# Weight blocks of the memory values and of the last down projection get places outside the ring of slots

## The diff under test

The value blocks leave the ring: they load into four places in `RH`, two for each pair of blocks, from the moment when the last `bg` product is done. Values 0 and 1 are made behind column block 1 and values 2 and 3 behind column block 2; none is made behind column block 0. Values 2 load when values 0 are done, values 3 when values 1 are done. The two down blocks of group 10 load into `MKV` once the attention is over, ahead of the last gate block in GpSimd's order; those of group 9 stay in the ring.

```diff
@@ -77,7 +77,7 @@
 SIGS_DMA = (
     "d_setup d_idb d_cst d_mask d_rot d_rotp d_mem d_srp d_sr0 d_sr1 d_sr2 d_so0 d_so1 d_so2 d_mst0 d_mst1 d_mvo d_sc d_scp d_scs "
     "d_x0 d_x1 d_w0 d_w1 d_w2 d_w3 d_c0 d_c1 d_c2 d_c3 d_m4 d_g d_y0 d_y1 "
-    "d_xa0 d_xa1 d_xa2 d_xa3 d_xa4 d_xb0 d_xb1 d_xb2 d_xb3"
+    "d_xa0 d_xa1 d_xa2 d_xa3 d_xa4 d_xb0 d_xb1 d_xb2 d_xb3 d_v0 d_v1 d_v2 d_v3"
 ).split()
 
 
@@ -235,6 +235,8 @@
     k.onp = oof[:, 1280:2304]
     k.hmT = oof.bitcast(BF16)[:, 0:4096].rearrange("p (k t) -> p k t", k=KC)
     k.hT = k.RH[:, :].rearrange("p (k t) -> p k t", k=KC)
+    k.vslot = [k.RH[:, 4096 * i:4096 * i + 4096].rearrange("p (a b) -> p a b", a=8) for i in range(4)]
+    k.dlast = [k.MKV[:, i, :].rearrange("p (a b) -> p a b", a=4) for i in range(2)]
     k.hprevT = k.RA[:, 0:KC * TP].rearrange("p (k t) -> p k t", k=KC)
     k.catT = k.RA[:, :].rearrange("p (k t) -> p k t", k=KC)
     k.xres = k.RX[:, :].rearrange("p (t d) -> p t d", t=NT)
@@ -289,11 +291,7 @@
         if i > 0:
             k.wbg.append(w.std(k.w_in, CBG + 256 * i))
         k.wmk.append(w.std(k.w_mk, 512 * i + 256))
-    k.wmixo, k.wmv = [], []
-    for cb in range(4):
-        k.wmixo.append([w.half(k.w_mix_out, kh, cb) for kh in range(2)])
-        for i in ((cb,) if cb < 2 else (2, 3) if cb == 2 else ()):
-            k.wmv.append([w.half(k.w_mv, kh, i) for kh in range(2)])
+    k.wmixo = [[w.half(k.w_mix_out, kh, cb) for kh in range(2)] for cb in range(4)]
     k.wxq, k.wxo = [], []
 
     def xq_blocks(hd):
@@ -314,7 +312,6 @@
             k.wup[g].append(w.std(k.w_up, 512 * g + 256 * j))
         if g > 0:
             k.wdown.append([w.down(k.w_down, g - 1, j) for j in range(2)])
-    k.wdown.append([w.down(k.w_down, NG - 1, j) for j in range(2)])
 
 
 def psf(k, bank, n=512, off=0):
@@ -635,17 +632,16 @@
 
 
 def pe_mem_values(k, pe, cb):
-    S, W = k.S, k.W
-    for j in k.wmv[cb]:
-        pe.wait_ge(*W.landed(j))
+    S = k.S
+    s0 = 2 * (cb % 2)
+    for kh in range(2):
+        pe.wait_ge(*S["d_v%d" % (s0 + kh)].at("mv", cb))
     for t in range(2):
         if cb > 0:
             pe.wait_ge(*S["a_mm"].at("v", cb - 1, t))
         for kc in range(KC):
-            ins = pe.matmul(psf(k, 4 + t), k.hmT[:, kc, 128 * t:128 * t + 128], W.tile(k.wmv[cb][kc // 8])[:, kc % 8, :], start=kc == 0, stop=kc == KC - 1)
+            ins = pe.matmul(psf(k, 4 + t), k.hmT[:, kc, 128 * t:128 * t + 128], k.vslot[s0 + kc // 8][:, kc % 8, :], start=kc == 0, stop=kc == KC - 1)
         ins.then_inc(*S["p_mm"].tick("v", cb, t))
-    for j in k.wmv[cb]:
-        k.used[j] = ("p_mm", ("v", cb, 1))
 
 
 TBX = [(0, 512), (512, 512), (1024, 130)]
@@ -720,9 +716,9 @@
                 pe_norm(k, pe, n0 + t - LAG)
         for j in blks[cb]:
             k.used[j] = ("p_op", (st, cb, NT - 1))
-        if cb == 0:
-            pe.wait_ge(*S["v_bg"].at(3, 1))
-        for i in ((cb,) if cb < 2 else (2, 3) if cb == 2 else ()):
+        for i in ((), (0, 1), (2, 3), ())[cb]:
+            if i == 0:
+                pe.wait_ge(*S["v_bg"].at(3, 1))
             pe_mem_values(k, pe, i)
 
 
@@ -984,9 +980,9 @@
             k.used[ju] = ("p_proj", ("up", i))
         if 0 < g < NG - 1:
             pe_down(k, pe, g - 1, 4 * g + 3)
-    for jd in (k.wdown[NG - 2], k.wdown[NG - 1]):
-        for j in jd:
-            pe.wait_ge(*W.landed(j))
+    for i in range(2):
+        pe.wait_ge(*W.landed(k.wdown[NG - 2][i]))
+        pe.wait_ge(*S["d_v%d" % i].at("down"))
     pe.wait_ge(*S["v_dn"].at(NG - 3, NT - 1, 3))
     pe.wait_ge(*S["v_hid"].at(4 * NG - 1, 2))
     for t in range(NT):
@@ -996,8 +992,9 @@
                 pe.wait_ge(*S["v_dn"].at(NG - 1, t - 2, cb))
             for i in range(8):
                 g, k_ = NG - 2 + i // 4, i % 4
+                w = W.tile(k.wdown[g][cb // 2]) if i < 4 else k.dlast[cb // 2]
                 ins = pe.matmul(psf(k, b), k.hid[:, g % 2, k_, 128 * t:128 * t + 128],
-                                W.tile(k.wdown[g][cb // 2])[:, k_, 512 * (cb % 2):512 * (cb % 2) + 512], start=i == 0, stop=i == 7)
+                                w[:, k_, 512 * (cb % 2):512 * (cb % 2) + 512], start=i == 0, stop=i == 7)
             ins.then_inc(*S["p_dn"].tick(NG - 1, t, cb))
 
 
@@ -1886,7 +1883,21 @@
         src = k.ck if i < 8 else k.cv
         pool.dma_start(out=k.ring[:, n % 4, :], in_=src[hd, i % 8]).then_inc(*S["d_c%d" % (n % 4)].tick(n))
 
-    weights(0, k.wxo[0][0])
+    def values(cb):
+        for kh in range(2):
+            i = 2 * (cb % 2) + kh
+            pool.dma_start(out=k.RH[:, 4096 * i:4096 * i + 4096], in_=k.w_mv[2 * cb + kh]).then_inc(*S["d_v%d" % i].tick("mv", cb))
+
+    weights(0, k.wmixo[2][0])
+    pool.wait_ge(*S["p_proj"].at("bg", 3, 1))
+    values(0)
+    values(1)
+    weights(k.wmixo[2][0], k.wxq[0])
+    pool.wait_ge(*S["p_mm"].at("v", 0, 1))
+    values(2)
+    pool.wait_ge(*S["p_mm"].at("v", 1, 1))
+    values(3)
+    weights(k.wxq[0], k.wxo[0][0])
     pool.wait_ge(*S["p_op"].at(0, 3, NT - 1))
     for n in range(4):
         cache(n)
@@ -1901,7 +1912,11 @@
         while done + 2 < len(k.W.blocks) and k.freed[done - NSLOT] <= step:
             weights(done, done + 1)
             done += 1
-    weights(done, len(k.W.blocks))
+    weights(done, k.wgate[NG - 1][0])
+    pool.wait_ge(*S["p_pv"].at(15, 1))
+    for i in range(2):
+        pool.dma_start(out=k.MKV[:, i, :], in_=k.w_down[2 * (NG - 1) + i]).then_inc(*S["d_v%d" % i].tick("down"))
+    weights(k.wgate[NG - 1][0], len(k.W.blocks))
 
 
 
```

## The program it belongs to

```python
def mixer_sublayer(x, pos, s0, conv_buf, ln_g, w_in, conv_w, gn_g, w_out):
    ...
    mix = jnp.concatenate([ret_out, conv_out], axis=-1) @ w_out      # (T, 2048) @ (2048, 2048)
    return x + mix, s_new, new_buf

def memory_kv(mem, ln_mem_g, w_mk, w_mv):
    B, N, _ = mem.shape                                              # N = 256 memory tokens
    hm = rmsnorm(mem, ln_mem_g)
    mk = (hm @ w_mk).reshape(B, N, XA_HEADS, XA_DIM)
    mv = (hm @ w_mv).reshape(B, N, XA_HEADS, XA_DIM)
    return mk, mv

def ffn_sublayer(x, ln_g, w_gate, w_up, w_down):
    h = rmsnorm(x, ln_g)                                             # hidden width 5632 = 11 groups of 512
    return x + (jax.nn.silu(h @ w_gate) * (h @ w_up)) @ w_down
```

## The kernel as it stood

| what | value |
|---|---|
| median of the runs | 2418.6 us |
| the profiled execution | 2419.99 us, span 2417.9 us |
| spans of the 8 cores | 2397.9 to 2417.9 us |
| granted TensorE clock, mean of each core | 0.966 to 0.970 |
| TensorE matmuls busy (PE) | 2205.6 us, 91% of the span |
| VectorE busy (DVE) | 867.3 us, 36% |
| ScalarE busy (ACT) | 504.3 us, 21% |
| software DMA queue (weights and caches) | 174.11 MB, 41.7% of 16 engines |
| VectorE's wait for the residual (RX<-xs) in the output stage | 5.4 us, once |

### Its profile

How to read it: one execution, slowest core, us unless ns; L and a number is a source line. 1 busy time by engine, 2 the same in 40 slices (tenths; PEclk the granted TensorE clock), 3 DMA queues, 4 the chain that set the end, 5 groups by cost and what they waited for, 6 DMA issues and landing times.

```text
span 2417.9 us, 33166 instructions; the slowest of 8 cores (2397.9 to 2417.9 us)
## 1 busy us (share of the span) xinstructions
PE 2205.6 (91%) x13014; PEld 1129.4 (47%) x13265; DVE 867.3 (36%) x1309; ACT 504.3 (21%) x962; POOL 105.4 (4%) x203
## 2 busy tenths in 40 slices
PE   2999997777999887999999899999999999999988
PEld 1444554444555433554454454544544445445443
DVE  1333674443332111523437304143242241340416
ACT  2442455554000001432134200000000000000002
POOL 0000000000000000011111000000000000000000
PEclk9999998888999988999999999999999999999989
DMA  8324134443856756579898333334333333333333
GB/s 204 118 89 86 36 79 114 105 104 99 179 104 108 166 100 105 96 125 157 146 172 153 55 68 70 55 68 82 59 70 70 70 70 68 62 64 68 62 79 157
DMA packets 44841, 238.31 MB, mean 99 GB/s; under 512 B 5300, under 2 KB 8084, under 8 KB 22932
## 3 DMA queue, kind: packets, MB, share of 16 engines
q0 software_dynamic: 28656, 174.11, 41.7%
q1 hardware_dynamic: 16036, 62.09, 7.7%
HBM read 389.69 MB, written 20.59 MB: 170 GB/s over the span
## 4 chain that ended last, share of the span: by engine, by line
PE 81%; DMA 6%; ACT 5%; issue 4%; DVE 3%; SPq 0%; DVEq 0%; POOL 0%; ACTq 0%; POOLq 0%
PE PS L346 40%; PE PS L1026 12%; PE PS L797 5%; PE PS L413 4%; PE PS L715 4%; PE PS L776 3%; PE PS L393 3%; PE PS L999 3%; DMA SL<-w_mix_out 2%; DMA RX<-xprev 1%; DMA RA<-cv 1%; PE PS L632 1%; PE PS L356 1%; ACT oo L1180 1%; ACT RA L1166 1%
## 5 line engine op out<-in xcount | busy, mean ns | idle before, releaser
L346 PE MATMUL PS<-RH,SL 128*128 128x512 bf16 (+2 forms) x5504 | 921.2, 325 | 8.9 <-DVE RA L1608 2.0
L346 PEld LDWEIGHTS PS<-RH,SL 128*128 128x128 bf16 x5616 | 474.9, 98 | 452.1 <-issue 5.2
L1815 DVE TENSOR_TENSOR RA<-RA,PS 128x512 bf16<-128x512 f32 x132 | 65.3, 550 | 624.7 <-PE PS L346 623.7
L1026 PE MATMUL PS<-SL,RA 128*128 128x512 bf16 x1270 | 280.9, 379 | 2.2 <-DVE RA L1815 0.3
L1835 DVE TENSOR_TENSOR RX<-RX,PS 128x512 f32<-128x512 f32 x360 | 246.0, 687 | 85.0 <-PE PS L1026 52.2
L1387 ACT ACTIVATE RA<-PS 128x512 f32<-128x512 f32 x132 | 55.4, 492 | 907.2 <-PE PS L346 900.3
L1026 PEld LDWEIGHTS PS<-SL,RA 128*128 128x128 bf16 x1296 | 125.7, 98 | 154.7 <-issue 4.9
L715 PE MATMUL PS<-SL,RA 128*128 128x512 bf16 x564 | 132.1, 394 | 19.3 <-DMA SL<-w_mix_out 18.6
L393 PE MATMUL PS<-RH,SL 128*128 128x512 bf16 (+2 forms) x790 | 144.4, 338 | 3.8 <-issue 2.6
L797 PE MATMUL PS<-SL,RA 128*128 128x512 bf16 x555 | 127.8, 383 | 1.6 <-issue 0.6
L1764 DVE TENSOR_TENSOR RX<-RX,PS 128x512 f32<-128x512 f32 x144 | 96.8, 686 | 50.5 <-PE PS L797 49.9
(11 more groups left out here) (188 smaller groups left out, 1567.4 us busy)
## 6 DMA issues: line engine op xcount, KB each, us to landing
SL<-w_in POOLq DMA_DIRECT2D x24, 1024.0 KB, 11.2
SL<-w_gate POOLq DMA_DIRECT2D x22, 1024.0 KB, 8.2
SL<-w_up POOLq DMA_DIRECT2D x22, 1024.0 KB, 8.3
SL<-w_down POOLq DMA_DIRECT2D x22, 1024.0 KB, 8.3
RA<-ck POOLq DMA_DIRECT2D x32, 512.0 KB, 8.8
RA<-cv POOLq DMA_DIRECT2D x32, 512.0 KB, 11.9
RX<-xp SPq DMA_DIRECT2D x13, 1024.0 KB, 5.5
RX<-xprev SPq DMA_DIRECT2D x8, 1024.0 KB, 9.8
```

What stands on the lines that cost most here:

```text
L346: ins = pe.matmul(psf(k, b0 + i, n), w[:, kc, 128 * c:128 * c + 128], src[:, kc, t0:t0 + n], start=kc == 0, stop=kc == KC - 1)
L1026: ins = pe.matmul(psf(k, down_bank(n)), k.hid[:, g % 2, k_, 128 * t:128 * t + 128], w[:, k_, co:co + 512], start=k_ == 0, stop=k_ == 3)
L1815: dve.tensor_tensor(out=k.hid[:, g % 2, i % 4, t0:t0 + n], in0=k.gsb[:, t0:t0 + n], in1=psf(k, bank, n), op=ALU.mult).then_inc(*S["v_hid"] ...
```

## Expected

TensorE was taken as the bound, broken by waits for weight blocks: 30.7 + 4.5 + 9.8 = 45 us could go, less 4 us for late loads, net 41 us: 2419 - 41 = 2378 us, range 2367 to 2393.

## Timing with the edit

The edit saved 0.71% of the run time.

The changed kernel takes 2402.34 us (median of 11 runs) against 2422.04 us (median of 10) in the same session; the ratio is 0.9929, with a 95% interval of 0.9917 to 0.994. By the ratio that is 17 us less, where 41 us had been forecast. (Some executions of any kernel here are disturbed and much longer; the ratios leave them out, the medians don't.)

The account below looks back on a forecast made before the run.

Parts of the forecast that it names:

- 41 us had been forecast: Whole kernel: net gain after taking 4 us off the 45 us that could go, 2419 - 41 = 2378 us.
- 18.6 + 12.1 us of waits for weight blocks: Mixer's output stage: TensorE's waits for weight blocks at L715 (18.6 us) and L645 (12.1 us), all on its path.
- 9.8 us wait for the last down blocks: End of the kernel: the last down blocks wait 9.8 us for slots that the last projections free; counted as removable.
- 4 us for a late last value block or a late residual tile: Output stage: 4 us taken off the gain, as residual loads share the engines with thirteen blocks that must land.
- VectorE already waited 5.4 us: Output stage, kernel before: VectorE's wait for the residual's own loads, given as a reason for taking 4 us off.
- The prediction's way to a slower kernel: Output stage: value loads hold up residual tiles and output blocks, some 12 us four times; 2427 us. Slower by over 2%: 0.02.
- 8 to 9.5 us: From 796 to about 919 us: landing time per block when thirteen blocks follow one another, some 105 to 123 us.
- 4 to 5 us to slower matmuls after waits: Output stage: TensorE runs slower right after waits (31 value matmuls, 8 output matmuls), some 4 to 5 us more to gain.
- the pace of the first 141: Output stage: the first 141 output matmuls took 31.03 us, a pace at which 8 would take about 1.9 us.
- the 45 us that had been taken for the most: Whole kernel: the most that could go, 30.7 + 4.5 + 9.8 = 45 us, all on TensorE's path.

Follow-up runs that it names:

- this second part of the change alone: The kernel before, with only the last two down blocks loading into the memory of keys and values; one usable time, 2411.13 us, no ratio.

## Review

### Why the prediction was wrong

**The main cause.** The forecast was 2378 us (2367 to 2393) and the time was 2402. The two sets of waits that the change was to remove did go. In the mixer's output stage one new wait of 29.5 us (core 5, the slowest) took the place of waits for weight blocks that were 22.7 us on that core and 30.7 us on core 0, the slowest before. Four weight blocks of the memory values (value blocks) are now issued in one burst when the last convolution product is done. The burst falls on small stores, of which the last takes 25.1 us instead of 10.9, and on the residual tiles that may load only after them: the loads of the first column block take 26.8 and 30.5 us instead of 4.8 and 6.2. VectorE waited 39.9 us for the tiles and TensorE 29.5 us for VectorE. With the value blocks held until the first residual tiles had landed, and nothing else changed, TensorE's wait was 0.9 us and the kernel took 2372.1 us, ratio 0.9807 against 0.9929: 29.5 us less, give or take 6 by the two intervals.

**What was right: the waits for weight blocks.** The prediction took 18.6 + 12.1 us of waits for weight blocks in the output stage as lying on TensorE's path and removable. In the changed kernel none is left on any core.

**What was right: the end.** It took the 9.8 us wait for the last down blocks as gained. A 1.8 us wait for VectorE remained, and faster matmuls made up for it: from the start of the last separate down product to the end core 0 needed 2417.9 - 2268.0 = 149.9 us before and 2390.3 - 2251.2 = 139.1 us after, 10.8 us less. The last stage alone, behind the wait, took 76.7 us before and 73.8 us after, at a mean granted clock of 0.90 and 0.95. On core 5 the end was 10.0 us shorter. With this second part of the change alone the same 1.8 us wait was left; its one usable time, 2411.13 us, doesn't settle what it is worth.

**The step that failed.** "I take off 4 us for a late last value block or a late residual tile" named the late residual tile and sized it seven times too small: the wait measured 29.5 us. The sum saw that residual loads and weights share the DMA engines, and that VectorE already waited 5.4 us. It priced this as shared bandwidth over the stage and left out the chain that made the cost: the loads can't be issued before small stores have landed, and the last stores were issued in the same microsecond as the burst. The two delays, 14 us on the store and 24 us on the load behind it, follow one another, and only 10.4 us of slack stand against them (39.9 - 29.5). That took 25.5 us more than allowed for out of the 41 us. With one of the two delays gone the wait was small. With only two value blocks in the burst the store still took 24.0 us, but the first loads only 6.1 and 9.1 us, and TensorE waited 7.2 us at most. With the burst held until the stores had landed, TensorE waited 0.9 us on seven cores and 12.4 us on one. The prediction's way to a slower kernel had the burst hold up residual tiles and output blocks "by some 12 us four times" (48 less 41 is 7 us, where it says 8); the delay came once, at 29.5 us, on the residual alone.

**A weight block was priced too high.** The prediction gave each block 8 to 9.5 us, from a stretch in which two blocks were under way. With the value blocks held back, the DMA engines had no idle time from 830 to 860 us (a busy share of 1.02) and moved 187 GB/s, or one block of 1.05 MB in 5.6 us. All blocks were in time, and no wait for a block was seen.

**The clock was priced too low.** The prediction gave 4 to 5 us to slower matmuls after waits, from two places only (eight matmuls at the pace of the first 141 take 1.8 us, not 1.9; that matters little). Before, on core 0, the output matmuls of column blocks 1 and 2 took 2.52 + 31.45 and 3.57 + 32.24 us against 31.03 for those of block 0, and the products of all four value columns 30.97 us against 27.96 in the changed kernel: 2.9 + 4.8 + 3.0 = 10.7 us. The granted clock shows it. Of the kernel before, core 0, then of the kernel with the value blocks held back, core 1 (length, PE busy, granted clock, DMA share, GB/s):

```profile
830.00:860.00 30.00, 21.23 (x86) 0.83 0.84 145
840.00:842.00 2.00, 0.00 (x0) 0.50 0.95 167
846.00:848.00 2.00, 2.00 (x6) 0.50 1.03 168
850.00:852.00 2.00, 1.95 (x10) 1.00 0.89 143
```

```profile
830.00:860.00 30.00, 29.39 (x137) 1.00 1.02 187
```

TensorE waited 3.84 us from 833.4 us and 4.88 us from 839.8 us. In the second wait the clock was at 0.50, its lower level, and the first matmuls behind it still ran at that (six in 2 us, against ten at 1.00). The mean over the 30 us is 0.83. The slowest output matmul took 634 ns before and 379 ns with the value blocks held back. The Trainium skill, "TensorE: Matmul & The Clock Gate", part 1, says that the array runs at 2.4 GHz when it has been busy and at 1.2 GHz when it has been idle. The trace agrees: 0.50 in the second of two gaps and right after it, 1.00 in the stretch without gaps. So with the value blocks held back the kernel gained 46.7 us (2418.8 x 0.0193; 42 to 52 by the interval), no less than the 45 us that had been taken for the most, though waits of 0.9 and 1.8 us were left.

**One core stood for all.** The prediction's sum was read on core 0 alone, the slowest before. Starts of the first and the last output matmul, and the span, in us:

| core | output stage before | output stage after | span before | span after |
|---|---|---|---|---|
| 0 | 795.5 to 993.7: 198.2 us | 793.2 to 980.6: 187.4 us | 2417.9 | 2390.3 |
| 5 | 794.7 to 982.3: 187.6 us | 797.0 to 985.2: 188.2 us | 2398.2 | 2400.8 |
| 1, value blocks held back | | 798.4 to 956.6: 158.2 us | | 2369.3 |

Core 5 had only 14.9 + 7.8 = 22.7 us of block waits to lose and got 29.5 us in their place, so its stage gained nothing, and it became the slowest. On core 0 the output stage gave 10.8 us, the end 10.8 us and the attention stage 5.2 us of the 27.6 us by which its span fell. On core 5 the attention stage (first to last matmul of the attention's output product) was 9.5 us longer, 280.3 us against 270.8. The same stage took 270.8 to 279.5 us on the cores before and 271.5 to 280.3 after. What sets this spread was not tried and stays open.

### What to carry to other kernels

Memory that comes free makes an earlier load possible, but other transfers may start at the same moment, as here. Before bulk loads move there, list what else is issued in the same few microseconds, what waits for it, and with how much slack; here one wait of GpSimd on the urgent load was worth about 29 us. Price a chain "store, then load over it" by its latencies one after the other, not by bandwidth, and read waits on the fastest core as well as on the slowest, since the change has to shorten all of them.

### What was not expected of the hardware

- A 128 KB store took 10.9 us beside the two weight loads of the kernel before, 25.1 us beside six and 24.0 us beside four. In the stretch from 780 to 900 us on core 5 of the changed kernel the software queue moved 10.97 MB in 1499 packets (7.3 KB each) and the hardware queue 4.60 MB in 2753 packets (1.7 KB each). The Trainium skill, "DMA: Bandwidth & Descriptors", section on queues, rings and completion order, says that each engine takes turns between its queues packet by packet. An estimate from that rule and these sizes gives the weights four fifths of the bytes while both queues have work. No run here changed the size of the packets, so whether this made the store late is not shown.
- A load that was issued just ahead of the burst was not held up. With the burst held until the stores had landed, the 768 KB residual load, issued half a microsecond ahead of it, took 4.6 to 6.8 us on the eight cores, as before the change (4.4 to 6.7 us). The 256 KB load, issued at the same moment as the first value block, took 7.0 to 14.9 us on seven cores and 27.2 us on the eighth. Issued 23 to 26 us behind the burst, in the changed kernel, the same two took 25.5 to 27.3 and 28.5 to 31.4 us.
- Issuing can itself be held up: with the burst under way one issue of a residual load took 21.17 us on SyncE (20.0 to 21.9 us on the eight cores), where such an issue took at most 1.03 us on the same core before. It delayed only the tiles of later column blocks, which nothing waited for.
